# Start addresses of the matmul operands in a 33,000-instruction layer kernel: weights on multiples of 64 bytes, activations 16 or 48 bytes past one

**Profiler page.** How to read it: one execution, slowest core, us unless ns; L and a number is a source line. 1 busy time by engine, 2 the same in 40 slices (tenths; PEclk the granted TensorE clock), 3 DMA queues, 4 the chain that set the end, 5 groups by cost and what they waited for, 6 DMA issues and landing times. The chain is left out here.

```text
span 2463.8 us, 33339 instructions
## 1 busy us (share of the span) xinstructions
PE 2370.1 (96%) x13354; PEld 2022.4 (82%) x13354; DVE 1704.4 (69%) x1637; ACT 1009.7 (41%) x1252; POOL 917.0 (37%) x464
## 2 busy tenths in 40 slices
PE   7999899999899999879999999999989999999998
PEld 5888678778679999759999879999856668799997
DVE  5677577872388687778686769687776643596774
ACT  4324343332255344444353454354433332443442
POOL 1220312221148355357445327356221201383551
PEclk9999999999999999989999999999999999999999
DMA  4221222322322332213333232342210112223322
GB/s 150 71 83 53 68 85 85 102 81 94 99 82 91 102 119 87 86 52 120 103 103 102 70 125 90 106 130 73 91 52 21 34 51 91 89 92 105 120 83 72
DMA packets 217548, 216.57 MB, mean 88 GB/s; under 512 B 10577, under 2 KB 214992, under 8 KB 217424
## 3 DMA queue, kind: packets, MB, share of 16 engines
q1 hardware_dynamic: 216880, 214.61, 27.3%
q10 hardware_dynamic: 544, 0.20, 0.0%
HBM read 212.70 MB, written 2.10 MB: 87 GB/s over the span
## 5 line engine op out<-in xcount | busy, mean ns | idle before, releaser
L1168 PE MATMUL bank<-Xhi,whi 128*128 128x256 f32 x1152 | 322.8, 280 | 0.0
L1167 PE MATMUL bank<-Xlo,whi 128*128 128x256 f32 x1152 | 321.6, 279 | 0.0
L1166 PE MATMUL bank<-Xhi,wlo 128*128 128x256 f32 x1152 | 321.6, 279 | 0.0
L610 POOL TENSOR_TENSOR sums<-raw 128x512 f32<-128x512 f32 x72 | 148.4, 2061 | 437.1 <-DMA raw<-in_ffn_post_wg_dram 165.9
L910 ACT ACTIVATE whi<-raw 128x2048 fp32r<-128x2048 f32 x72 | 138.3, 1921 | 373.6 <-PE bank L1174 250.9
L724 ACT ACTIVATE whi<-raw 128x2048 fp32r<-128x2048 f32 x82 | 156.4, 1908 | 307.7 <-PE bank L1174 291.5
L1172 PE MATMUL bank<-xghi,wlo 128*128 128x512 f32 x640 | 258.3, 404 | 24.5 <-DVE xglo L1704 22.6
L1174 PE MATMUL bank<-xghi,whi 128*128 128x512 f32 x640 | 254.3, 397 | 0.0
L583 POOL TENSOR_TENSOR wlo<-raw,whi 128x2048 fp32r<-128x2048 f32 x25 | 121.2, 4847 | 352.9 <-ACT whi L724 352.9
L1693 DVE TENSOR_TENSOR wlo<-raw,whi 128x2048 fp32r<-128x2048 f32 x57 | 133.1, 2335 | 162.7 <-ACT whi L724 162.6
L1166 PE MATMUL bank<-Xhi,sxlo 128*128 128x256 f32 x864 | 244.4, 283 | 0.0
(11 more groups left out here) (334 smaller groups left out, 6068.8 us busy)
## 6 DMA issues: line engine op xcount, KB each, us to landing
raw<-in_ffn_w_up_dram SPq DMA_DIRECT2D x22, 1024.0 KB, 5.1
raw<-in_ffn_pre_wg_dram SPq DMA_DIRECT2D x22, 1024.0 KB, 5.4
raw<-in_ffn_pre_wu_dram SPq DMA_DIRECT2D x22, 1024.0 KB, 5.4
raw<-in_ffn_post_wg_dram SPq DMA_DIRECT2D x22, 1024.0 KB, 5.4
raw<-in_ffn_post_wu_dram SPq DMA_DIRECT2D x22, 1024.0 KB, 5.4
raw<-in_ffn_pre_wd_dram SPq DMA_DIRECT2D x24, 768.0 KB, 4.2
raw<-in_ffn_post_wd_dram SPq DMA_DIRECT2D x24, 768.0 KB, 4.2
raw<-in_w_in_dram SPq DMA_DIRECT2D x14, 1024.0 KB, 5.0
```

Of the source, the lines that this page charges most:

```text
L610: nc.gpsimd.tensor_tensor(s1, a21, a22, ALU.add).then_inc(adds_done[h], 1)
L1166: nc.tensor.matmul(bank, wl, x, start=first, stop=False, skip_group_check=True)
L1167: nc.tensor.matmul(bank, w, xl, start=False, stop=False, skip_group_check=True)
L1168: return nc.tensor.matmul(bank, w, x, start=False, stop=last, skip_group_check=True)
```

**Starting point.**

| what | value |
|---|---|
| time, median of 3 runs (lowest, highest) | 2465.43 us (2465.18, 2465.66) |
| the profiled execution's own time, and its span | 2465.55 us, 2463.8 us |
| granted TensorE clock, mean of the span | 0.985 |
| busy: TensorE matmul, weight load | 2370.1 us (96%), 2022.4 us (82%) |
| busy: VectorE, ScalarE, GpSimd | 1704.4, 1009.7, 917.0 us |
| matmuls `bank<-Xhi/Xlo, whi/wlo`, 256 columns | 3 groups of x1152 |
| matmuls `bank<-chi/clo, sxhi/sxlo`, 512 columns | 3 groups of x352, means 389 to 390 ns |
| matmuls `bank<-chi/clo, whi/wlo`, 512 columns | 3 groups of x352, means 394 to 396 ns |
| matmuls `bank<-Xhi/Xlo, sxhi/sxlo`, 512 columns | 3 groups of x96 |

**Computes.**

```python
def swiglu(u, wg, wu, wd):
    return (jax.nn.silu(u @ wg) * (u @ wu)) @ wd

# first block
h = rmsnorm(x, pre_ffn_g[l])
u = causal_dwconv(jnp.einsum('btd,df->btf', h, ffn_w_up[l]), ffn_conv_w[l])
gate, val = jnp.split(u, 2, axis=-1)
y = jnp.einsum('btf,fd->btd', jax.nn.silu(gate) * val, ffn_w_down[l])
# second block, twice
h = h + 0.5 * swiglu(rmsnorm_2(h, ffn_pre_norm[l]), ffn_pre_wg[l], ffn_pre_wu[l], ffn_pre_wd[l])
...
h = h + 0.5 * swiglu(rmsnorm_2(h, ffn_post_norm[l]), ffn_post_wg[l], ffn_post_wu[l], ffn_post_wd[l])
```

**Patch.** No instruction is added, taken out or reordered; the SBUF tiles get other start addresses. The small constants now come first, with 96 bytes of unused room behind them (`gap`), then the large tiles. Each pair of x block tiles becomes one tile with 64 bytes to spare and starts 16 bytes (4 elements) into it in slots 0 and 2 and 48 bytes (12 elements) into it in slots 1 and 3. The gated activations start 16 bytes into theirs.

```diff
-        xT = sb("xT", [P, DT * T])
-        raw = sb("raw", [P, 2 * UNIT])
-        whi = sb("whi", [P, 2 * UNIT], F32R)
-        wlo = sb("wlo", [P, 2 * UNIT], F32R)
...
         cols = sb("cols", [P, NVEC])
         cw = sb("cw", [P, 3 * 2 * FT])
...
         rowsum = sb("rowsum", [P, 8])
+
+        sb("gap", [P, 24])
+        xT = sb("xT", [P, DT * T])
+        raw = sb("raw", [P, 2 * UNIT])
+        whi = sb("whi", [P, 2 * UNIT], F32R)
+        wlo = sb("wlo", [P, 2 * UNIT], F32R)
...
 
         flex = ExitStack()
         xghi = sb("xghi", [P, DT * T], F32R, flex)
...
+        X_AT = (4, 12, 4, 12)
         for j in range(2):
-            Xhi[j] = sb(f"Xhi{j}", [P, 7 * HT], F32R, f2)
-            Xlo[j] = sb(f"Xlo{j}", [P, 7 * HT], F32R, f2)
+            X = sb(f"X{j}", [P, 14 * HT + 16], F32R, f2)
+            Xhi[j], Xlo[j] = (X[:, X_AT[j] + h * 7 * HT:X_AT[j] + (h + 1) * 7 * HT] for h in range(2))
 ...                              # the same for slots 2 and 3
-        chi = sb("chi", [P, 6 * T], F32R, f2)
-        clo = sb("clo", [P, 6 * T], F32R, f2)
+        cs = sb("cs", [P, 12 * T + 16], F32R, f2)
+        chi, clo = (cs[:, 4 + h * 6 * T:4 + (h + 1) * 6 * T] for h in range(2))
...
-        y1_gap = sb("y1_gap", [P, 2 * 7 * HT], F32, y1)
+        y1_gap = sb("y1_gap", [P, 2 * 7 * HT + 16], F32, y1)
```

More of the change, by code:

```diff
@@ L163, in build @@
         rowsum = sb("rowsum", [P, 8])
+        sb("gap", [P, 24])
[3 more added lines that the diff above has]
+        wlo = sb("wlo", [P, 2 * UNIT], F32R)
+        R = sb("R", [P, T])
+        acc = sb("acc", [P, T])
+        sq = sb("sq", [P, 2 * T])
+        work = sb("work", [P, 6 * T])
+        Tt, At, Ut = (work[:, 2 * j * T:2 * (j + 1) * T] for j in range(3))
         flex = ExitStack()
```

**Effect.** New time over old: 0.9988, so close to no change.

| what | before | after |
|---|---|---|
| time, median of 20 runs | 2464.98 us | 2462.22 us |
| ratio after/before, 95% interval | | 0.9988 (0.9982 to 0.9993) |
| profiled execution, its span | 2465.55, 2463.8 us | 2463.93, 2462.1 us |
| granted TensorE clock | 0.985 | 0.984 |
| TensorE matmul busy | 2370.1 us | 2363.6 us |

What follows compares the result with a forecast made beforehand. TensorE was taken to bound the kernel, its matmuls busy for 96% of the span. Gains of 9 and 11 us less 8 us net 12 us, plus 6 us for x: 2465.4 - 18 = 2447 us, between 2412 and 2473 us.

Steps and rivals of the forecast that it cites:

- TensorE sets the time, and addresses act through its steps.: Whole kernel: matmuls are busy for 96% of the span, so time changes by the distance between matmul starts.
- `xghi` gains 6 ns a matmul, 11 us.: Three groups moving `xghi`, some 3 x 630 matmuls: same offset as `whi` gains 6 ns each, 11 us.
- An off-line stationary tile costs with short matmuls: 256-column matmuls: stationary `sxhi` 32 past a 64-byte multiple costs; moved onto one, 3 x 864 gain 3.5 ns each, 9 us.
- Long matmuls over `sxhi` lose 8 us.: 3 x 352 and 3 x 96 matmuls of 512 columns: moving tile at another offset, 6 ns lost each, 8 us.
- x at 16 or 48 gains 1 ns on each of 6,048, 6 us.: 256-column matmuls on x blocks: offsets of 16 or 48 instead of 32 bytes may give 6 us more.
- The other way that the prediction named: Moving reads straddle lines: 3 ns on 6,048 short matmuls and 2,112 on `chi`, 24 us, giving 2477 us; slower had 0.17.
- The large groups have no idle time before them, and waits grow only slightly.: TensorE's large matmul groups: no idle time before them; waits on VectorE grow only slightly as TensorE quickens; no us given.

**Why the forecast of 2447 us missed the 2462 us measured.**

The main cause: the step of these back-to-back fp32r matmuls (the time from one start to the next), each with a weight load of its own, depends on the distance between the start addresses of the stationary and the moving tile, modulo 256 bytes as far as tried. The change brought one set of tiles to the best distance and moved others off theirs. With 512 columns distance 0 is the best tried (227 ns; 233 ns at 32). With 256 columns it is the worst (120 ns) and 32 the best tried (117 ns). The proof is a kernel with the same instructions in which x alone stands 32 bytes off and all else at distance 0: 2440.5 us against 2465.8 before, ratio 0.9896. The change took 2462.2 us because its x, sums, gated activations and attention output came to distances such as 16, 48, 112, 128 and 144, and because 7 us of the gain came back as waits.

Point by point:

- **TensorE sets the time, and addresses act through its steps.** Right: in each kernel the change in time is that of the steady steps, less the waits that come back.
- **`xghi` gains 6 ns a matmul, 11 us.** Right: 233.4 to 227.3 ns, 11.0 us. The same gain on `ahi` and the query latents, 672 matmuls and 4.1 us, was left out of the sum.
- **"An off-line stationary tile costs with short matmuls", so that `sxhi` on a multiple of 64 gains 3.5 ns, 9 us.** Wrong, and the step that failed first. It read a difference between two groups as a matter of one operand, where both operands differed in relation. Measured, 119.7 to 118.7 ns, 2.6 us, so 6 of the 9 us were missing. With all tiles on multiples of 256 bytes these matmuls took 120.0 ns; with `sxhi` 32 past a multiple of 64 and x on one, 116.7.
- **Long matmuls over `sxhi` lose 8 us.** Right: 4.6 us on the gated activations and 1.6 us on x, 6.2 in all. That a long matmul costs more when its two tiles stand at different offsets was the right rule; the short ones depend on the same distance, with the other sign.
- **x at 16 or 48 gains 1 ns on each of 6,048, 6 us.** Wrong in sign, and the largest miss: those over `whi` went from 116.9 to 118.4 ns, 5.2 us more, where 6 us less were forecast for all. The other way that the prediction named, 3 ns more on each short matmul and on `chi` because such an offset makes reads straddle lines, came at half its size over `whi` only; over `sxhi` the short ones became 1.0 ns shorter. Its reason does not hold either: with x at offset 0 and everything else at 0 too, the short ones were slowest, 120.0 ns.
- **The large groups have no idle time before them, and waits grow only slightly.** Wrong: 7.0 us. The row read for it already had 24.5 us of idle time before `xghi` over `wlo`, 1.6 of them for the low half of the weights. In the up projection of the first FFN, two units of weights took 22.4 us in all eight traces, however fast TensorE's steps were. 96 matmuls that were 0.6 us faster ended in a wait of 0.5 us for the low half of the weights, nine times over, 4.8 us; that the trace showed only one wait of 1.3 us there before did not mean that there was room, only that TensorE and the weight preparation took equally long. In the pool mixer another 2.4 us went to a VectorE operation that ran beside GpSimd's additions (1.22 to 2.97 us, and the two behind it 5.18 to 7.78).

In numbers: forecast 11 + 9 + 6 - 8 = 18 us; found 8.4 us in the steady steps, less 7.0 us of waits, 1.4 us between the two traces and 2.8 us between the medians (executions of the changed kernel alone lie between 2458.2 and 2464.5 us). Putting the offsets of x and of the gated activations back to zero, with the new order of the tiles kept, took 2456.8 us, ratio 0.9961: the new order is what helps, and the offsets on top take 5.5 us of it away.

What stays open: why the step depends on the distance. The attention output at the same distance of 128 took 232.4 ns in the changed kernel and in one with 128 bytes of room in front of the x tiles, but 233.4 ns with all large tiles of the changed kernel 32 bytes lower, so something besides the distance counts a little. Distances other than 0, 16, 32 and 128 were seen only mixed with others, and 16 alone only with 512 columns. Only 32 and 288 were compared for the period of 256 bytes, beside 0 and 128. The pool mixer's 2.4 us were read from traces and not tested: the slower 2.97 us stand in two of the eight, the changed kernel and the one with everything 32 bytes lower, and not in the one with 128 bytes of room in front of x, which has the mixer's tiles at the same addresses. So they belong to the timing of that execution and not to the addresses of those tiles, and what set that timing is not known.

**What to carry to other kernels.**

Where a stream of matmuls has no idle time and each loads its own weights, compare the steps from start to start of groups with equal shapes: a difference of a few ns may be a matter of addresses, and what to vary is the distance between the two operands' tiles, group by group, as long and short matmuls wanted different ones here. Write down the offsets of all tiles behind a pad too, since each moves what lies behind it. A gain in TensorE's pace counts only in stages where nothing else already takes just as long; steps that are equal in length there look like no wait at all.

**What the runs showed of the hardware.**

- Two fp32r streams with the same instructions and the same clock differ by 2.7% (233.4 and 227.2 ns with 512 columns) and 2.8% (120.0 and 116.7 ns with 256), in opposite directions, by operand distance alone. With every large tile at distance 0, the durations of the 256-column matmuls of one source line are 283 ns from least to greatest; at mixed distances they spread, from 275 to 286 or 288 ns after the change.
- The Trainium skill, "SBUF — State Buffer", Specifications (TRN2), gives lines of 16 bytes and says that each crossing to a new line costs. By that alone these kernels should not differ, as every large tile starts on a multiple of 16 in all of them; the traces show 120.0 against 116.7 ns.
- The same VectorE operation on 128x1024 elements took 1.22 us in one trace and 2.97 us in the other beside the same three GpSimd additions. The Trainium skill, "SBUF — State Buffer", Terms, says that these two engines hold a shared port pair exclusively and the loser waits; the traces agree in kind, with 1.75 us more on VectorE and 0.56 us less on GpSimd where VectorE started 0.01 us later.
